# Second layer of a two-layer encoder step: the sample's projections in column tiles, split rotary scores, and one order per engine

## The chip, the cores and the metric

The kernel runs on one core of one Trainium2 chip. The metric is the device time of one execution in microseconds (us); the figure for a kernel is the median of its runs.

## What is computed

One inference step of an encoder with two layers, for a prompt of 512 rows and a sample of 32 rows that has 128 earlier positions in caches. The first layer (stick-breaking attention, 16 heads) is not touched. The second is latent attention with 8 heads, in fp32:

```python
latent, kpe = shared_kv(x, ...)               # 512 + 64 columns, kpe rotated
kv = (latent @ w_kv_b).reshape(..., 8, 256)   # per head: key part, value
k_nope, v = rms_norm(kv[..., :128], g_knope), kv[..., 128:]
qa = rms_norm(h @ w_in_b[:, :512], g_qa)
q = (qa @ w_q_b).reshape(..., 8, 192)         # per head: 128 + 64 rotary
qn = rms_norm(q[..., :128], g_qn)
qp = rope(rms_norm(q[..., 128:], g_qp), pos)
s = (qn @ k_nope.T + qp @ kpe.T) * 192 ** -0.5
p = softmax(where(mask, s, -1e30))            # 64-row chunk mask
x = x + (silu(gate) * (p @ v)) @ w_o_b
```

The sample's queries see their own 32 keys and the 128 cached ones; its keys and values need the same projections as the prompt's.

## The kernel before

Rows are handled in tiles of 128: four of the prompt, one of the sample (32 rows, the tile filled up to 128) and one of the cached latent. Every large product is made of three: weights and activations are split into a high and a low part of type fp32r (whi and wlo, lath and latl, qat 0 and 1), and `three` (lines 492 to 494) multiplies high by high, high by low and low by high.

The second layer goes over four pairs of heads. A pair's weights are 384 columns of w_q_b beside 512 of w_kv_b, in four pieces of 128 rows: SP loads a piece into raw, ScalarE writes its rounded copy to whi (line 1278), VectorE the rest to wlo (line 1921); there are two slots. A fill (`FILL_D`) projects pair 0 alone. Then three full steps run the attention of one pair while the next is projected, and a last step (`LAST_D`) runs the attention of pair 3 beside the first products with w_o_b. What a full step does stands in one list, `STEP_D`; each engine walks the same list and does its part of every entry:

- Q, K: a tile's query chunk (12 products of 384 columns) or key/value chunk (12 of 512) on TensorE into one of two PSUM banks, squares on ScalarE (lines 1583, 1586) with the values' copy (1591), sums on VectorE (2215 to 2224), the power -1/2 on GpSimd (1840). There are 11 chunks: Q of tiles 0 to 4, K of tiles 0 to 5.
- N: the norm of a chunk on VectorE (2240 for keys; 2247 to 2266 for queries with the rotation), into qn2 or kn2.
- X, Y: the transposes of a normed query (three of 128 columns: two heads and the rotary part of both) or key (two), line 1088, and the copy out of PSUM on ScalarE (1599, 1604). P is the Y of the last chunk, done in the next step.
- S: scores of one unit, and its maximum, exponential (1614). Unit 0 is the sample (lines 1101, 1103); units 1 to 8 are two heads by four query tiles, with 512, 384, 256 and 128 keys. Line 1109 multiplies the 128 plain dimensions in fp32, line 1111 the 64 rotary ones in fp32 (the two heads lie in the two halves of 128 rows), line 1113 adds the mask.
- R: the sum's reciprocal and the scaling of prob on VectorE (2283, 2285). T: transposes of prob (1123) and their copy (1632). O: the product with the values (1134, 1135, 1139) and the gate (2296).
- W: one piece of the weight split. In the last step: H splits the gated output (1638, 2302), E and F are products with w_o_b (1156 to 1158), U the sample's product with w_o_b in column tiles (1168).

SP loads a pair's weights as soon as the raw buffer's earlier pieces are split, a full step ahead.

## Time and profile before

| | us |
|---|---|
| median of 3 runs | 768.97 (768.83 to 769.12) |
| the profiled execution | 769.24 |
| its span, first to last instruction | 767.4 |
| TensorE busy in the span | 736.8 |
| VectorE busy | 433.9 |
| ScalarE busy | 323.8 |
| GpSimd busy | 118.1 |

The second layer's heads begin at about 494.6 us of the span with the fill, the three full steps begin at 526.3, 580.0 and 633.6, the last step at 687.9, and what follows its attention at 721.6. A busy time counts the records of an engine; matmul records overlap, since the next starts before the one ahead has drained. "x2" at an fp32 product is one product in two records.

### The profile page before, as it was taken

The page shows a single profiled execution, that of the slowest core. Times are in us where ns is not written, and L with a number is a line of the kernel's source. Part 1 is how long each engine was busy: PE and PEld are TensorE (multiplying, and loading weights), DVE is VectorE, ACT ScalarE, POOL GpSimd, SP SyncE. Part 2 cuts the span into 40 slices and gives each one's busy share as a digit, 9 for nine tenths or more (in the row PEclk, how much of TensorE's full clock was granted, in tenths as well). Part 3 has the DMA queues.
Part 4 walks back from the last instruction along what each step waited for, and adds up shares of the span by engine and source line. Part 5 has one row for each costly group of instructions (what it writes and reads, how often), then busy time and mean ns, then how long its engine had stood idle before and what let it go on. Part 6 is the DMA issues. An engine that isn't in the chain of part 4 may idle for free.

```text
span 767.4 us, 13646 instructions
## 1 busy us (share of the span) xinstructions
PE 736.8 (96%) x4769; PEld 609.8 (79%) x4769; DVE 433.9 (57%) x1068; ACT 323.8 (42%) x824; POOL 118.1 (15%) x184
## 2 busy tenths in 40 slices
PE   5999999999999999999999999999999999999996
PEld 4888888888888888688899799996776767665685
DVE  5637585757676767642446433185665665655433
ACT  7354444454444443324626433244443443344421
POOL 3312021111111111000112101232211111120011
PEclk9999999999999999999999999999999999999999
DMA  8441313222222222160342513220010020013303
GB/s 242 127 141 33 114 51 98 61 86 63 82 63 83 65 83 84 57 226 27 144 147 64 167 39 112 81 71 27 25 49 24 29 69 15 0 42 110 111 1 116
DMA packets 69721, 61.95 MB, mean 81 GB/s; under 512 B 7560, under 2 KB 56224, under 8 KB 69664
## 3 DMA queue, kind: packets, MB, share of 16 engines
q1 hardware_dynamic: 69664, 61.20, 25.4%
q8 instruction: 34, 0.56, 0.3%
q14 instruction: 23, 0.19, 0.1%
HBM read 51.02 MB, written 10.17 MB: 80 GB/s over the span
## 4 chain that ended last, share of the span: by engine, by line
PE 88%; DVE 5%; ACT 3%; issue 1%; POOL 1%; DMA 1%; SPq 0%; DVEq 0%; POOLq 0%; ACTq 0%
PE bank L492 17%; PE bank L494 16%; PE bank L493 16%; PE bank L793 3%; PE bank L827 3%; PE bank L803 3%; PE bank L837 2%; PE bank L1111 2%; PE bank L1139 2%; PE bank L839 2%; PE bank L838 2%; PE bank L1156 2%; PE bank L1158 2%; PE bank L1157 2%; PE bank L1109 2%; PE bank L705 2%
## 5 line engine op out<-in xcount | busy, mean ns | idle before, releaser
L492 PE MATMUL bank<-whi,hthi 128*128 128x384 f32 (+3 forms) x376 | 130.2, 346 | 1.2 <-DVE lat L2163 0.8
L494 PE MATMUL bank<-whi,htlo 128*128 128x384 f32 (+3 forms) x376 | 125.4, 334 | 0.0
L493 PE MATMUL bank<-wlo,hthi 128*128 128x384 f32 (+3 forms) x376 | 125.4, 334 | 0.0
L492 PEld LDWEIGHTS bank<-whi,hthi 128*128 128x128 f32 x376 | 70.7, 188 | 6.8 <-issue 4.3
L492 PE MATMUL bank<-hthi,whi 128*128 128x272 f32 x256 | 75.2, 294 | 0.0
L1274 ACT ACTIVATE whi<-raw,g_col 128x512 fp32r<-128x512 f32 (+2 forms) x104 | 65.3, 686 | 19.7 <-PE bank L839 15.6
L494 PE MATMUL bank<-hthi,wlo 128*128 128x272 f32 x256 | 73.5, 287 | 0.0
L493 PE MATMUL bank<-htlo,whi 128*128 128x272 f32 x256 | 73.5, 287 | 0.0
L1917 DVE SCALAR_TENSOR_TENSOR wlo<-raw,g_col,whi 128x512 fp32r<-128x512 f32 (+2 forms) x104 | 68.6, 708 | 6.6 <-ACT whi L1274 6.5
L493 PEld LDWEIGHTS bank<-wlo,hthi 128*128 128x128 f32 x376 | 70.9, 189 | 1.5
L494 PEld LDWEIGHTS bank<-whi,htlo 128*128 128x128 f32 x376 | 70.6, 188 | 1.7
L1766 POOL TENSOR_TENSOR rstd<-msq,neg_half 128x4 f32<-128x4 f32 x32 | 36.1, 1129 | 220.1 <-DVE msq L1967 220.1
L1840 POOL TENSOR_TENSOR rstd<-msq,neg_half 128x2 f32<-128x2 f32 (+1 forms) x44 | 36.9, 838 | 153.3 <-DVE msq L2224 153.3
L2022 DVE TENSOR_TENSOR_SCAN left<-stay,seen 128x512 f32<-128x512 f32 (+3 forms) x64 | 52.3, 818 | 2.2 <-ACT stay L1387 2.1
L492 PEld LDWEIGHTS bank<-hthi,whi 128*128 128x128 f32 x256 | 48.1, 188 | 1.3 <-issue 1.2
L493 PEld LDWEIGHTS bank<-htlo,whi 128*128 128x128 f32 x256 | 48.2, 188 | 0.0
L494 PEld LDWEIGHTS bank<-hthi,wlo 128*128 128x128 f32 x256 | 48.1, 188 | 0.0
L2027 DVE TENSOR_TENSOR wgt<-left 128x512 f32<-128x512 f32 (+4 forms) x72 | 34.0, 473 | 22.7 <-PE bank L803 20.4
L1407 ACT ACTIVATE wt<-bank 128x512 f32<-128x512 f32 (+3 forms) x64 | 27.1, 443 | 44.6 <-PE bank L803 44.6
L1614 ACT ACTIVATE prob<-bank,neg_max 128x512 f32<-128x512 f32 (+4 forms) x36 | 18.4, 512 | 56.3 <-DVE neg_max L2277 56.3
L492 PE MATMUL bank<-whi,lath 128*128 128x512 f32 x96 | 39.4, 410 | 0.0
L1921 DVE TENSOR_TENSOR wlo<-raw,whi 128x1024 fp32r<-128x1024 f32 (+1 forms) x28 | 32.0, 1164 | 12.4 <-ACT whi L1278 12.4
(220 smaller groups left out, 1534.3 us busy)
## 6 DMA issues: line engine op xcount, KB each, us to landing
raw<-in_w_in_a SPq DMA_DIRECT2D x64, 256.0 KB, 3.7
raw<-in_w_in_b SPq DMA_DIRECT2D x24, 256.0 KB, 3.6
raw<-in_w_o_a SPq DMA_DIRECT2D x16, 256.0 KB, 3.0
raw<-in_w_kv_b SPq DMA_DIRECT2D x16, 256.0 KB, 2.9
raw<-in_w_o_b SPq DMA_DIRECT2D x16, 256.0 KB, 3.4
raw<-in_w_q_b SPq DMA_DIRECT2D x16, 192.0 KB, 2.4
x_in<-in_x_prompt SPq DMA_DIRECT2D x4, 512.0 KB, 5.3
out<-qkn SPq DMA_DIRECT2D x8, 256.0 KB, 2.4
```

What stands on the lines that cost most here:

```text
L492: eng.matmul(dst, st[0], mv[0], start=(k == 0), stop=False)
L493: eng.matmul(dst, st[0], mv[1], start=False, stop=False)
L494: mm = eng.matmul(dst, st[1], mv[0], start=False, stop=(k == n - 1))
L793: pe.matmul(SCR[(par + u) % 2][:, 0:(i + 1) * P], qkt[r, par, 0, i * P:(i + 1) * P], qkt[r, par, 1, 0:(i + 1) * P], start=True, stop=True) ...
L1274: last = nc.scalar.activation(hi, w, ACT.Copy, scale=scale)
L1407: nc.scalar.activation(wt[:, i % 2, 0:i + 1, h, :], TRB[ub][:, 0:(i + 1) * P].rearrange("p (j c) -> p j c", j=i + 1), ACT.Copy).then_inc(s ...
L1766: nc.gpsimd.tensor_tensor(rstd[:, sl, :], msq[:, sl, :], neg_half[:, :], ALU.pow).then_inc(s_rs, 1)
L1840: nc.gpsimd.tensor_tensor(rstd[:, sl, 0:w], msq[:, sl, 0:w], neg_half[:, 0:w], ALU.pow).then_inc(s_rs2, 1)
L1917: last = v.scalar_tensor_tensor(out=lo, in0=w, scalar=scale, in1=hi.bitcast(F32), op0=ALU.mult, op1=ALU.subtract)
L1921: v.tensor_tensor(wlo[slot][:, c], raw[:, c], whi[slot][:, c].bitcast(F32), ALU.subtract).then_inc(s_lo, 1)
L2022: v.tensor_tensor_scan(out=left[0:r, ub, SEQ - n:SEQ][:, ::-1], data0=back, data1=mask[:, ::-1], initial=1.0, op0=ALU.mult, op1=ALU.max).t ...
L2027: v.tensor_tensor(wgt[0:r, ub, 0:n], left[0:r, ub, SEQ - n + 1:SEQ + 1], left[0:r, ub, SEQ - n:SEQ], ALU.subtract).then_inc(s_wgt, 1)
```

## The change

The sample's rows no longer pass as a tile through the split products. Its latent and query activations are kept unsplit in `smp_t` (32 columns per row block), and a new chunk "B" multiplies them with the unsplit weights in raw, in fp32: `sample_d` makes 28 products, each into 32 of the bank's 128 partitions, so that keys of two heads and plain queries of two heads stand in four groups of 32 rows, and the rotary queries and the values beside them. One norm (`sample_norm_d`) serves the four groups, and a turn "Z" of two transposes brings them to their places. Chunks Q4 and K4 are gone: 10 chunks instead of 11. Since B reads raw, SP loads the next weights only after it.

The rotary score is made of split operands: the keys as krh and krl (made once, in the latent stage), the query's high and low parts (`rope_hi` on ScalarE, entry "V"; `rope_lo` on GpSimd) stacked in 128 rows per head. Two fp32r products then cover all four combinations. A query's turn has four transposes and two copies.

STEP_D becomes three lists, one each for TensorE, ScalarE and VectorE (GpSimd follows the third). FILL_D has the new entries and its weight splits later; in LAST_D W stands behind the last T. The rest moves buffers.

```diff
-CD = TT + LT
-CHUNKS = [(w, t) for t in range(LT) for w in "QK" if (w, t) != ("Q", TT)]
+CHUNKS = [("B", NT)] + [(w, t) for t in range(NT) for w in "QK"] + [("K", TT)]
+CD = len(CHUNKS)
 CHUNK_D = {s: n for n, s in enumerate(CHUNKS)}
-TURN = {"Q": "X", "K": "Y"}
-STEP_D = [("Q", 0), ("P", 5), ("N", 0), ("K", 0), ("S", 0), ("N", 1), ("R", 0), ("Q", 1), ("X", 0), ("S", 1),
-          ("N", 2), ("Y", 0), ("R", 1), ("T", 0), ("K", 1), ("S", 2), ("N", 3), ("W", 0), ("R", 2), ("O", 0),
-          ("T", 1), ("Q", 2), ("S", 3), ("X", 1), ("N", 4), ("R", 3), ("K", 2), ("Y", 1), ("Q", 3), ("T", 2),
-          ("S", 4), ("N", 5), ("W", 1), ("R", 4), ("T", 3), ("X", 2), ("S", 5), ("N", 6), ("R", 5), ("T", 4),
-          ("K", 3), ("N", 7), ("Y", 2), ("S", 6), ("W", 2), ("R", 6), ("O", 1), ("T", 5), ("X", 3), ("Q", 4),
-          ("S", 7), ("R", 7), ("N", 8), ("T", 6), ("K", 4), ("Y", 3), ("N", 9), ("W", 3), ("S", 8), ("R", 8),
-          ("T", 7), ("K", 5), ("X", 4), ("N", 10), ("T", 8), ("Y", 4), ("O", 2)]
+TURN = {"B": "Z", "Q": "X", "K": "Y"}
+SQ, SK = NT + 1, NT + 1
+def chunk(n):
+    return CHUNKS[n]
+def turn(n):
+    return TURN[CHUNKS[n][0]], CHUNKS[n][1]
+PE_D = [chunk(0), ("P", TT), chunk(1), ("S", 0), ("S", 1), turn(0), chunk(2), ("T", 0), ("S", 2),
+        ("T", 1), turn(1), chunk(3), ("O", 0), ("S", 3), ("T", 2), turn(2), chunk(4), ("S", 4), ("T", 3), 
+        chunk(5), turn(3), ("T", 4), ("S", 5), ("O", 1), turn(4), chunk(6), ("S", 6), ("T", 5), turn(5), chunk(7), ("S", 7),
+        ("T", 6), turn(6), ("S", 8), chunk(8), ("T", 7), ("T", 8), turn(7), chunk(9), turn(8), ("O", 2)]
+ACT_D = [chunk(0), ("P", TT), chunk(1), ("S", 0), turn(0), ("S", 1), chunk(2), ("T", 0), ("V", 0), ("W", 0),
+         ("S", 2), ("T", 1), turn(1), chunk(3), ("S", 3), ("T", 2), turn(2), ("W", 1), ("V", 1), chunk(4), ("S", 4),
+         ("T", 3), chunk(5), turn(3), ("T", 4), ("W", 2), ("S", 5), ("V", 2), turn(4), chunk(6), ("T", 5), ("S", 6),
+         turn(5), chunk(7), ("T", 6), ("S", 7), turn(6), ("S", 8), ("W", 3), ("V", 3), chunk(8), ("T", 7), ("T", 8),
+         turn(7), chunk(9), turn(8)]
+DVE_D = [chunk(0), ("N", 0), ("S", 0), chunk(1), ("R", 0), ("S", 1), ("N", 1), ("R", 1), chunk(2), ("S", 2), ("N", 2),
+         ("W", 0), ("R", 2), chunk(3), ("O", 0), ("S", 3), ("N", 3), ("R", 3), chunk(4), ("S", 4), ("N", 4), ("R", 4),
+         ("W", 1), chunk(5), ("S", 5), ("N", 5), ("R", 5), ("O", 1), ("W", 2), chunk(6), ("S", 6), ("N", 6), ("R", 6),
+         chunk(7), ("S", 7), ("S", 8), ("N", 7), ("R", 7), ("R", 8), chunk(8), ("N", 8), ("W", 3), chunk(9), ("N", 9),
+         ("O", 2)]
...
 FILL_D = []
-for _j, _chunk in enumerate(CHUNKS):
-    FILL_D.append(_chunk)
+for _j in range(CD):
+    FILL_D.append(chunk(_j))
     if _j:
         FILL_D.append(("N", _j - 1))
+    if _j > 2:
+        FILL_D.append(turn(_j - 3))
     if _j in (2, 4, 6, 8):
-        FILL_D.append(("W", (_j - 2) // 2))
-    if _j > 2:
-        FILL_D.append((TURN[CHUNKS[_j - 3][0]], CHUNKS[_j - 3][1]))
-FILL_D += [("N", CD - 1)] + [(TURN[CHUNKS[_j][0]], CHUNKS[_j][1]) for _j in (CD - 3, CD - 2)]
+        FILL_D.append(("V", _j // 2 - 1))
+    if _j in (5, 7, 8, 9):
+        FILL_D.append(("W", (5, 7, 8, 9).index(_j)))
+FILL_D += [("N", CD - 1), turn(CD - 3), turn(CD - 2)]
...
-          ("R", 7), ("E", 5), ("F", 2), ("T", 6), ("S", 8), ("R", 8), ("W", 0), ("F", 3), ("T", 7), ("H", 6), ("F", 4),
-          ("F", 5), ("T", 8), ("E", 6), ("F", 6), ("O", 2)]
+          ("R", 7), ("E", 5), ("F", 2), ("T", 6), ("S", 8), ("R", 8), ("F", 3), ("T", 7), ("H", 6), ("F", 4),
+          ("F", 5), ("T", 8), ("W", 0), ("E", 6), ("F", 6), ("O", 2)]
...
+                if m:
+                    sp.wait_ge(s_proj2, CD * (m - 1) + 1)
...
+                    if g == G_OB:
+                        sp.wait_ge(s_proj2, CD * (MP - 1) + 1)
...
+            def sample_d(q, par):
+
+                b = chunk_bank(q, par, 0)
+                chunk_free(q, 0)
+                for k in range(KL):
+                    pe.wait_ge(s_raw[k], raw_count(G_D + q))
+                    w = raw[:, k * WD:(k + 1) * WD]
+                    for j, c0 in enumerate((WQ, WQ + NOPE + VD, 0, QK)):
+                        pe.matmul(b[j * SMP:(j + 1) * SMP, 0:P], smp_t[:, j // 2, k, :], w[:, c0:c0 + P],
+                                  start=(k == 0), stop=(k == KL - 1), skip_group_check=True)
+                for k in range(KL):
+                    w = raw[:, k * WD:(k + 1) * WD]
+                    ropes = w[:, 0:WQ].rearrange("p (h d) -> p h d", h=2)[:, :, NOPE:QK]
+                    for j, (m, mv) in enumerate(((1, ropes), (0, w[:, WQ + NOPE:WQ + NOPE + VD]),
+                                                 (0, w[:, WD - VD:WD]))):
+                        mm = pe.matmul(b[j * SMP:(j + 1) * SMP, P:2 * P], smp_t[:, m, k, :], mv,
+                                       start=(k == 0), stop=(k == KL - 1), skip_group_check=True)
+                mm.then_inc(s_proj2, 1)
...
-                c = CHUNK_D["Q" if what == "X" else "K", t]
+                c = CHUNK_D[{"Z": "B", "X": "Q", "Y": "K"}[what], t]
+                if what == "Z":
+                    pe.wait_ge(s_nrm2, SQ * q + 1)
+                    pe.wait_ge(s_dve2, CD * q + c + 1)
+                    if begun(CD * q + c):
+                        pe.wait_ge(s_xev2, CD * q + c)
+                    pe.transpose(XB[:, 0:P], qn2[:, 1, 0:P], ident[:, :])
+                    pe.transpose(XB[:, P:P + SMP], qn2[0:SMP, 1, P:2 * P], ident[0:SMP, 0:SMP]).then_inc(s_xp2, 1)
+                    return
                 if what == "X":
-                    pe.wait_ge(s_nrm2, TT * q + t + 1)
+                    pe.wait_ge(s_dve2, CD * q + c + 1)
+                    pe.wait_ge(s_qlo, NT * q + t + 1)
                 else:
                     pe.wait_ge(s_dve2, CD * q + c + 1)
                 if begun(CD * q + c):
                     pe.wait_ge(s_xev2, CD * q + c)
-                src, n = (qn2, 3) if what == "X" else (kn2, 2)
+                src, n = (qn2, 4) if what == "X" else (kn2, 2)
                 for m in range(n):
                     mm = pe.transpose(XB[:, m * P:(m + 1) * P], src[:, t % 2, m * P:(m + 1) * P], ident[:, :])
...
-                        pe.matmul(b[o, 0:SKEY], q2t[:, par, h, SEQ:TOK], k2t[:, par, h, SEQ:KEYS],
+                        pe.matmul(b[o, 0:SKEY], q2n[:, par, h, SEQ:TOK], k2t[:, par, h, SEQ:KEYS],
                                   start=True, stop=False)
-                        mm = pe.matmul(b[o, 0:SKEY], q2t[r, par, 2, SEQ:TOK], kpet[r, SEQ:KEYS],
+                        mm = pe.matmul(b[o, 0:SKEY], q2s[r, par, :], kpet[r, :],
                                        start=False, stop=True)
                     mm.then_inc(s_score2, 1)
                     return
                 h, i = UNIT_D[u]
-                r = slice(h * ROPE, (h + 1) * ROPE)
-                pe.matmul(b[:, 0:(i + 1) * P], q2t[:, par, h, i * P:(i + 1) * P], k2t[:, par, h, 0:(i + 1) * P],
+                pe.matmul(b[:, 0:(i + 1) * P], q2n[:, par, h, i * P:(i + 1) * P], k2t[:, par, h, 0:(i + 1) * P],
                           start=True, stop=False)
-                pe.matmul(b[:, 0:(i + 1) * P], q2t[r, par, 2, i * P:(i + 1) * P], kpet[r, 0:(i + 1) * P],
-                          start=False, stop=True)
+                for key in (krh, krl):
+                    pe.matmul(b[:, 0:(i + 1) * P], qr[par][:, h, i * P:(i + 1) * P], key[:, 0:(i + 1) * P],
+                              start=False, stop=key is krl)
...
+                    pe.wait_ge(s_dve2, CD * p + 1)
...
+                if what == "B":
+                    if begun(CD * q + c - 1):
+                        act.wait_ge(s_mean2, CD * q + c - 1)
+                    nc.scalar.activation(sqd[:, 0:P], b[:, 0:P], ACT.Square, accum_out=ssq[:, c % 2, 0:1])
+                    for h in range(2):
+                        r = slice(P + h * ROPE, P + (h + 1) * ROPE)
+                        last = nc.scalar.activation(sqd[0:SMP, r], b[0:SMP, r], ACT.Square,
+                                                    accum_out=ssq[0:SMP, c % 2, 2 + h:3 + h])
+                    last.then_inc(s_act2, 1)
+                    return
...
+                if what == "Z":
+                    for dst, c0 in ((k2t, 0), (q2n, 2 * SMP)):
+                        nc.scalar.activation(dst[:, par, :, SEQ:TOK], XB[:, c0:c0 + 2 * SMP].rearrange(
+                            "p (m c) -> p m c", m=2), ACT.Copy)
+                    nc.scalar.activation(q2s[:, par, :], XB[:, P:P + SMP], ACT.Copy).then_inc(s_xev2, 1)
+                elif what == "X":
+                    cols = slice(t * P, (t + 1) * P)
+                    nc.scalar.activation(qr[par][:, :, cols], XB[:, 2 * P:4 * P].rearrange("p (m c) -> p m c", m=2),
+                                         ACT.Copy)
...
+            def rope_hi(q, t):
+
+                act.wait_ge(s_nrm2, SQ * q + t + 2)
+                nc.scalar.activation(rope_part(t % 2, 0).bitcast(F32R),
+                                     pe_tmp2[:, 0, :].rearrange("p (h d) -> p h d", h=2), ACT.Copy).then_inc(s_qhi, 1)
...
-            for m in range(2):
-
-                pool.wait_ge(s_latm, TT)
-                nc.gpsimd.memset(qat[m][:, KL * TOK:QFLAT].bitcast(F32), 0.0).then_inc(s_zeros_d, 1)
...
+            def rope_lo(q, t):
+
+                pool.wait_ge(s_qhi, NT * q + t + 1)
+                nc.gpsimd.tensor_tensor(rope_part(t % 2, 1), pe_tmp2[:, 0, :].rearrange("p (h d) -> p h d", h=2),
+                                        rope_part(t % 2, 0), ALU.subtract).then_inc(s_qlo, 1)
...
+                if t == NT:
+                    dve.wait_ge(s_latx, i + 1)
+                    v.tensor_copy(smp_t[:, 0, :, :], bank[4][:, :].rearrange("p (k c) -> p k c", k=KL)[:, :, 0:SMP]
+                                  ).then_inc(s_lat_lo, 1)
+                    return
+                dve.wait_ge(s_lat_hi, i)
+                v.tensor_tensor(turned(latt[1], lat_slot(t), P), bank[4][:, :].rearrange("p (k c) -> p k c", k=KL),
+                                turned(latt[0], lat_slot(t), P).bitcast(F32), ALU.subtract).then_inc(s_lat_lo, 1)
+                if t < NT:
+                    c = slice(t * P, (t + 1) * P)
+                    dve.wait_ge(s_kpet_e, i + 1)
+                    v.tensor_tensor(krl[:, c], bank[5][:, 0:P], krh[:, c].bitcast(F32), ALU.subtract).then_inc(s_krl, 1)
...
+                if what == "B":
+                    dve.wait_ge(s_act2, CD * q + c + 1)
+                    v.tensor_scalar(msq[0:SMP, sl, 2:4], ssq[0:SMP, sl, 2:4], 1.0 / ROPE, EPS, ALU.mult,
+                                    ALU.add).then_inc(s_sum2, 1)
+                    v.tensor_scalar(msq[:, sl, 0:1], ssq[:, sl, 0:1], 1.0 / NOPE, EPS, ALU.mult,
+                                    ALU.add).then_inc(s_mean2, 1)
+                    return
...
+            def sample_norm_d(q, par, sl, b):
+
+                r = slice(0, SMP)
+                n3 = 3 * SQ * q
+                if begun(NT * q):
+                    dve.wait_ge(s_qlo, NT * q)
+                for h in range(2):
+                    last = v.scalar_tensor_tensor(out=pe_tmp2[r, 0, h * ROPE:(h + 1) * ROPE],
+                                                  in0=b[r, P + h * ROPE:P + (h + 1) * ROPE],
+                                                  scalar=rstd[r, sl, 2 + h:3 + h],
+                                                  in1=g_q[r, NOPE:QK], op0=ALU.mult, op1=ALU.mult)
+                last.then_inc(s_rope2, 1)
+                v.scalar_tensor_tensor(out=qn2[:, 1, 0:P], in0=b[:, 0:P], scalar=rstd[:, sl, 0:1], in1=g_heads[:, :],
+                                       op0=ALU.mult, op1=ALU.mult)
+                for h in range(2):
+                    last = v.tensor_copy(v2[r, par, h, NT, :], b[(h + 1) * SMP:(h + 2) * SMP, P:2 * P])
+                last.then_inc(s_dve2, 1)
...
+                v.tensor_tensor(qn2[r, 1, P:2 * P], pe_tmp2[r, 1, :], pe_tmp2[r, 2, :], ALU.add).then_inc(s_nrm2, 1)
...
+                if begun(NT * q + t):
+                    dve.wait_ge(s_qlo, NT * q + t)
...
-                v.tensor_tensor(qn2[:, t % 2, 2 * NOPE:WQ], pe_tmp2[:, 1, :], pe_tmp2[:, 2, :],
-                                ALU.add).then_inc(s_nrm2, 1)
+                v.tensor_tensor(pe_tmp2[:, 0, :], pe_tmp2[:, 1, :], pe_tmp2[:, 2, :], ALU.add).then_inc(s_nrm2, 1)
```

## Rows read from the trace of the kernel before

**Rows 1.** The page: busy time of an engine; the TensorE clock in 40 slices.

```profile
PE 736.8 (96%) x4769; PEld 609.8 (79%) x4769; DVE 433.9 (57%) x1068; ACT 323.8 (42%) x824; POOL 118.1 (15%) x184
PEclk9999999999999999999999999999999999999999
```

**Rows 2.** Busy by stretch, engines PE, PEld, DVE, ACT, POOL: fill, second step.

```profile
494.55:526.29 31.74, 30.34 (x160) 26.35 (x158) 23.51 (x84) 13.07 (x32) 9.46 (x12) 1.00 0.19 59
...
585.20:638.90 53.70, 52.12 (x255) 38.20 (x254) 32.84 (x115) 21.29 (x59) 9.21 (x11) 1.00 0.12 40
```

**Rows 3.** TensorE timeline, second full step: start, length, line, tiles, shape, count.

```profile
601.59 0.48 PE L492 MATMUL bank<-whi,lath 128*128 128x512 f32 x1
...
604.42 0.38 PE L1088 MATMUL bank<-ident,kn 128*128 128x128 f32 x2
604.55 0.42 PE L492 MATMUL bank<-whi,qat 128*128 128x384 f32 x1
...
607.37 0.48 PE L1111 MATMUL bank<-kpet,q2t 64*128 64x128 f32 x2
607.78 0.23 PE L1113 MATMUL bank<-chunk_mask,ident_b 128*128 128x128 bf16 x1
...
618.94 0.49 PE L1088 MATMUL bank<-ident,qn 128*128 128x128 f32 x3
619.19 0.42 PE L492 MATMUL bank<-whi,qat 128*128 128x384 f32 x1
...
621.38 0.59 PE L1109 MATMUL bank<-k2t,q2t 128*128 128x256 f32 x2
```

**Rows 4.** The chain that ended last: start, time to the next piece; 512, 384, 256.

```profile
590.30 1.05 PE bank L1111 x2
...
595.37 0.84 PE bank L1111 x2
...
600.72 0.62 PE bank L1111 x2
```

**Rows 5.** TensorE timeline, last step: the sample's product in column tiles.

```profile
699.26 1.95 PE L1168 MATMUL bank<-raw,sg 128*32 128x128 f32 x64
701.14 0.49 PE L1109 MATMUL bank<-k2t,q2t 128*128 128x128 f32 x2
```

**Rows 6.** TensorE timeline, latent stage: fp32r products of 256 columns after a transpose.

```profile
409.80 0.36 PE L492 MATMUL bank<-whi,hthi 128*128 128x256 f32 x1
410.00 0.28 PE L493 MATMUL bank<-wlo,hthi 128*128 128x256 f32 x1
410.12 0.28 PE L494 MATMUL bank<-whi,htlo 128*128 128x256 f32 x1
```

**Rows 7.** Waits of TensorE, whole span: total us, times, longest.

```profile
PE bank L1123 <- DVE prob L2285: 4.5, 6, 1.1
```

**Rows 8.** Groups by shape, first full step: total busy, mean ns, idle before.

```profile
L2252 DVE SCALAR_TENSOR_TENSOR qn<-bank,rstd,g_q 128x128 f32<-128x128 f32 x10 | 3.0, 343 | 0.0
...
L2277 DVE TENSOR_REDUCE neg_max<-bank 128x1 f32<-128x512 f32 x2 | 1.4, 690 | 0.9 <-PE bank L1113 0.9
...
L1614 ACT ACTIVATE prob<-bank,neg_max 64x160 f32<-64x160 f32 x1 | 0.4, 390 | 0.2 <-DVE neg_max L2277 0.2
...
L1840 POOL TENSOR_TENSOR rstd<-msq,neg_half 128x4 f32<-128x4 f32 x5 | 5.0, 1007 | 22.0 <-DVE msq L2224 22.0
```

**Rows 9.** TensorE timeline, end of the fill: a query's turn, and its wait.

```profile
524.86 0.52 PE L1088 MATMUL bank<-ident,qn 128*128 128x128 f32 x3 [0.90 <-ACT k2t L1604]
```

**Rows 10.** Timeline of the last step's end, VectorE and TensorE.

```profile
718.18 1.23 DVE L1921 TENSOR_TENSOR wlo<-raw,whi 128x1024 fp32r<-128x1024 f32 x1 [0.53 <-ACT whi L1278]
...
720.11 0.47 PE L1156 MATMUL bank<-whi,ghi 128*128 128x512 f32 x1 [1.31 <-issue]
```

**Rows 11.** DMA issues of the weight loads, 480 to 700 us.

```profile
DMA to landing us min/median/max: 2.3/2.8/3.8
```

**Rows 12.** The chain that ended last: the sample's score product.

```profile
585.27 0.39 PE bank L1101 x2
```

More of the change, by code:

```diff
@@ L1064, in query_d @@
                 three(pe, chunk_bank(q, par, c)[:, 0:WQ], [
-                    ([acol(qat[m], k, t) for m in range(2)],
+                    ([acol(qat[m], k, t, SEQ) for m in range(2)],
                      [(whi, wlo)[m][slot][:, k * WD:k * WD + WQ] for m in range(2)]) for k in range(KL)],
-                    piece(q + G_D, KL) if c == 0 else None).then_inc(s_proj2, 1)
+                    piece(q + G_D, KL) if c == 1 else None).then_inc(s_proj2, 1)
             def keyval_d(q, par, t):
@@ L1173, in step_d @@
             def step_d(p, par, att=True, ahead=True):
-                for what, n in order_d(p):
+                for what, n in order_d(p, PE_D):
                     if what in AHEAD:
@@ L1841, in rms_d @@
                                         ALU.pow).then_inc(s_rs2, 1)
+            def rope_lo(q, t):
+                pool.wait_ge(s_qhi, NT * q + t + 1)
+                nc.gpsimd.tensor_tensor(rope_part(t % 2, 1), pe_tmp2[:, 0, :].rearrange("p (h d) -> p h d", h=2),
+                                        rope_part(t % 2, 0), ALU.subtract).then_inc(s_qlo, 1)
             def step_d(p, par, ahead=True):
-                for what, n in order_d(p):
-                    if what in "QK" and ahead:
+                for what, n in order_d(p, DVE_D):
+                    if what in "BQK" and ahead:
                         rms_d(p + 1, 1 - par, what, n)
+                    elif what == "N" and ahead and CHUNKS[n][0] == "Q":
+                        rope_lo(p + 1, CHUNKS[n][1])
             step_d(-1, 1)
@@ L2233, in norm_d @@
                 dve.wait_ge(s_act2, CD * q + c + 1)
-                before = CD * q + (CHUNK_D[what, t - 2] + 1 if t > 1 else 0)
+                if what == "B":
+                    before = CD * (q - 1) + CHUNK_D["Q", NT - 1] + 1
+                elif t > 1:
+                    before = CD * q + CHUNK_D[what, t - 2] + 1
+                else:
+                    before = CD * q + (1 if (what, t) == ("Q", 1) else 0)
                 if begun(before):
@@ L2304, in step_d @@
             def step_d(p, par, att=True, ahead=True):
-                for what, n in order_d(p):
+                for what, n in order_d(p, DVE_D):
                     if what == "W":
@@ L2311, in step_d @@
                         split_piece(g, n, g % 2, COLS[g])
-                    elif what in "QK" and ahead:
+                    elif what in "BQK" and ahead:
                         sums_d(p + 1, 1 - par, what, n)
```

161 lines of the change are left out of this document (102 added, 59 removed).

## The prediction, made before the changed kernel was run

> **What bounds the kernel now.** First the page: TensorE is busy 96% of the 767.4 us span and its clock row shows full speed throughout [rows 1]. Then the busy table by stretch: the fill (first pair of heads projected, no attention) has 30.3 of 31.7 us on TensorE; a full step (attention of one pair, projection of the next) 52.1 of 53.7, VectorE 32.8, ScalarE 21.3, GpSimd 9.2 [rows 2]. So TensorE sets the time of every stretch the change touches, and the question is how many TensorE microseconds leave and whether the other engines, in their new orders, hand over in time. A record's length overlaps the next one's, so I cost an item by the distance between starts in the TensorE timeline.
>
> **Removed from TensorE.** For each of the four pairs, the query chunk and the key/value chunk of the sample tile: a query chunk runs from 619.19 to 621.38, 2.19 us; a key/value chunk from 601.59 to 604.42, 2.83 [rows 3]. Their turns go too: three transposes 0.25 us (618.94 to 619.19), two 0.13 (604.42 to 604.55) [rows 3]. Together 5.40 us per pair.
>
> The fp32 rotary product of 64 rows costs, start to next start, 1.05, 0.84 and 0.62 us at 512, 384 and 256 columns [rows 4] and 0.41 at 128 (607.37 to 607.78) [rows 3]; each occurs twice per pair. In its place stand two 128-row products of split operands. Their rate is that of the projections: (2.83 - 0.08)/12 = 0.229 us at 512, (2.19 - 0.08)/12 = 0.176 at 384, and at 256 columns 0.20 for the first after another kind (409.80 to 410.00), then 0.12 [rows 3, 6], so an entry costs 0.08. New prices: 0.54, 0.43 and 0.32; gains 0.51, 0.41 and 0.30. At 128 columns no row shows this type. Below: the 256-column rate carried on, 2 x 0.06 + 0.08 = 0.20. Above: both products at the price of the present one without its 0.08 entry, 2 x 0.33 = 0.66. I take the middle, 0.43, as no change. Per pair the gain is 2 x 1.22 = 2.4, between 2.0 and 2.9.
>
> The product that goes is 64 rows deep between neighbours of 128. "Mode switching requires drain" says the Trainium skill (TensorEngine Tiling (Array Packing), Key Properties); that speaks for the rotary edit and against the sample chunk below, which goes into 32-column tiles and out again. The rule names no time; the 0.08 us entry above is this case's nearest price, and by it the two switches make 0.16 per pair, a change of under 1 us in the whole sum.
>
> **Added to TensorE.** The sample chunk "B": 28 fp32 products of 32 stationary and 128 moving columns, in groups of four (q and k parts) and three (rotary and v) for each of four row blocks. The kernel has its like: line 1168 does 32 such products in groups of four, from 699.26 to 701.14, 1.88 us [rows 5], so 0.235 a group. Eight groups: 1.88, with an entry 2.0. Its turn "Z" is two transposes, 0.15. The four query turns get a fourth transpose: the third costs 0.25 - 0.13 = 0.12, so 4 x 0.1 = 0.4. Added per pair: 2.55.
>
> **TensorE sum.** A full step: -5.40 - 2.4 + 2.55 = -5.25 us. Bounds from the 128-column product: -4.8 and -5.7.
>
> **Can the others keep up?** All these are estimates from the groups by shape. ScalarE gains about 4.5 us a step (three squares with sums for B, three copies for Z, a second copy per query turn, four rotary halves "V") and drops 1.8: 24 of 48 us. VectorE drops a query chunk's operations (3.2) and a key chunk's (1.3), gains about 2.6: 31 of 48. GpSimd adds four subtractions. None is near full, so only order matters. I walked the three lists from the start of B with the row times. TensorE: B to 2.0, P 2.15, Q0 4.35, S0 5.9, S1 7.4, Z, K0 10.4, T0, S2 11.8, then T1. ScalarE squares B in three pieces (0.39 each, as the small exponential [rows 8]) to 3.2; VectorE's means 0.35; GpSimd's power 1.01 [rows 8] to 4.6; VectorE's N0, seven small operations near 0.3 [rows 8], to 6.6; then S0's maximum, Q0's sums (0.9), R0, S1's maximum (0.69 [rows 8]) to 9.0, N1 to 10.7, R1 to 11.4. T1 at 11.8 just finds its input. X0 needs V0 on ScalarE (11.9) and the GpSimd subtraction: not in the trace, between 0.3 (the smallest pieces here) and the power's 1.01, nearer the middle, 0.7. So X0 starts at 12.6, about 0.4 late. In the middle of the step each handoff has a whole chunk (2 to 3 us) to spare. At the end X3 waits again for V3 and its subtraction, 0.3, and T8 0.2. New idle about 1.0 us. Now a step loses 1.6: all six waits for "prob" (4.5 us, longest 1.1 [rows 7]) lie in the three full steps, where one shared order puts the weight split ahead of the scaling. Gain 0.5 a step.
>
> What waits behind the new waits: on ScalarE, V waits for VectorE's rotary sum with a weight split and the next exponential queued behind it; on GpSimd the subtraction waits for V with the next chunk's power behind it; VectorE's norm of the next query tile waits for that subtraction (one buffer), but comes over 4 us after it in the walk. On SP the load of the next pair's weights now waits for B, with all later weight loads behind it. B ends 2 us into a step, landing takes 2.3 to 3.8 us from issue [rows 11], eight issues about 4 us more: the last piece lies there at about 10, and the first split stands at about 12 on ScalarE, the last at 39. Hidden; if the first piece landed later than 12, each us would push the exponentials behind it and so T2.
>
> **The ends.** Fill: chunks and turns lose 5.0 and gain 2.5 as above without the rotary part, so -2.5. But its last weight split now stands on ScalarE between the last turns, where the turn already waits 0.90 for the copy [rows 9]; V3, W2 and W3 push the last two turns by about 1.4 us in my walk. Net -1.1, bounds 0 and -2.5. Last step: rotary -2.4; S1's exponential and R1 then come about 0.5 late for T1, since VectorE also makes the split output there; W0 moves behind T8, so VectorE's 1.23 us split no longer precedes the split output that TensorE waits 1.31 us for [rows 10]: -1.2. Net -3.1, bounds -1.5 and -4.1. In the latent stage a 0.3 us key split per tile is added on VectorE beside TensorE's projections: 0, at worst +0.5.
>
> Sum: 3 x (-5.25 - 0.5) = -17.3, fill -1.1, last step -3.1: **-21.5 us**. The profiled execution took 769.24 us, its span 767.4; the median is 768.97, 0.27 lower. 769.24 - 21.5 - 0.3 = **747.4 us**.
>
> **Rivals.**
> - *The handoffs bind* (chance 0.17). The orders turn out tighter than my walk: T1, X0, X3 and T8 each lose 1 us more, and the fill gains nothing: 3 x 4 + 1.1 = 13 less gained, 760 us; at half of it 754. For: VectorE serves norm, maximum and scaling in one queue, and T1's margin is 0.4. Against: in the row of a full step VectorE is 61% busy [rows 2]. The Trainium skill says that tiling speeds up TensorE but not the emptying of PSUM, which can become the bottleneck (TensorEngine Tiling (Array Packing), PSUM Bottleneck): that is this rival's direction, B costing 2 us on TensorE and about 6 on the engines that empty it.
> - *The split rotary product is no cheaper* (0.05): all four widths at today's price: 9.8 less gained, 757 us. Against: [rows 3, 6].
> - *Slower: the 32-column products run one after another* (0.04). The sample's small score products do: two records, 0.39 us each [rows 12]. 28 x 0.39 = 10.9 instead of 2.0 would give +8.9 for each of four pairs, 35.6: 783 us. It decides from 28 x 0.27, where B costs 5.4 us more than I take and the whole gain is gone. Against: line 1168, same shape and same grouping, 0.059 each [rows 5].
>
> **How the numbers follow.** Forecast, TensorE still the bound: 0.74, spread 742 to 752 (the 128-column price 3 x 0.5 + 0.5, fill 1.4, last step 1.3, idle 0.5 a step either way). Range 741 to 757: it takes in the milder half of the first rival. A change of 0.2%, 1.5 us, is about what this kernel's measurement can tell from none. Faster 0.94, same 0.02, slower 0.04.
>
> **What would show it.** Full steps of 47.5 to 48.5 us; B under 2.2 us; two rotary records of about 0.23 us at 512 columns; TensorE waits per step of about 1 us, at X0 and X3 rather than at "prob"; the 1.31 us wait in the last step gone. Wrong it would be if steps stay above 50 us with TensorE waiting for ScalarE or GpSimd, or if B takes several us.

## The result, and the profile of the changed kernel

The changed kernel takes 739.77 us (739.68 to 740.14, four runs) beside 769.05 (768.83 to 769.17) for the kernel before on the same chip: a ratio of 0.9621, 95% interval 0.9604 to 0.9637. It is faster, as forecast, by 29.3 us; the forecast was 21.5, and the time lies 1.2 us below the lower end of the range. The profiled execution took 739.68 us, its span 737.9.

In the page of the changed kernel TensorE is as full as before and has 26.2 us less work [rows 1]:

```profile
PE 710.6 (96%) x4901; PEld 600.8 (81%) x4901; DVE 429.1 (58%) x1054; ACT 329.1 (45%) x870; POOL 122.8 (17%) x194
```

The busy table by stretch, columns as in [rows 2]: fill, second full step, last step, what follows its attention.

```profile
494.93:525.13 30.20, 27.75 (x191) 23.95 (x191) 21.52 (x79) 13.99 (x43) 10.64 (x15) 1.00 0.19 63
...
571.06:617.00 45.94, 45.56 (x288) 35.85 (x287) 31.53 (x110) 22.88 (x71) 10.38 (x14) 1.00 0.12 41
...
663.26:692.79 29.53, 28.12 (x195) 20.17 (x195) 14.99 (x38) 13.74 (x36) 1.77 (x6) 1.00 0.37 120
692.79:737.90 45.11, 38.69 (x225) 31.16 (x223) 17.75 (x27) 9.78 (x22) 4.58 (x13) 0.96 0.20 72
```

Stretch by stretch against the kernel before:

| stretch | before, us | after, us | change | forecast |
|---|---|---|---|---|
| fill | 31.7 | 30.2 | -1.5 | -1.1 |
| three full steps | 161.4 | 138.1 | -23.3 | -17.3 |
| last step | 33.9 | 29.5 | -4.3 | -3.1 |
| after its attention | 45.8 | 45.1 | -0.7 | 0 |
| ahead of the fill | 494.55 | 494.93 | +0.4 | 0 |

So three quarters of the surplus is in the full steps: 45.94 us each, not 47.5 to 48.5. Within one, TensorE stands still for 0.38 us (45.94 - 45.56), where it was 1.58 [rows 2].

Two units in the TensorE timeline (start, length, line, tiles, shape), 512 and 128 columns, each up to the item behind it. L1187 is the plain product, L1190 the two split rotary ones, L1192 the mask:

```profile
594.98 1.02 PE L1187 MATMUL bank<-k2t,q2n 128*128 128x512 f32 x2
595.44 0.80 PE L1190 MATMUL bank<-krh,qr 128*128 128x512 f32 x1
596.08 0.40 PE L1190 MATMUL bank<-krl,qr 128*128 128x512 f32 x1
596.32 0.23 PE L1192 MATMUL bank<-chunk_mask,ident_b 128*128 128x128 bf16 x1
596.38 2.38 PE L1219 MATMUL bank<-wt,v 128*128 128x512 f32 x8
...
606.90 0.39 PE L1187 MATMUL bank<-k2t,q2n 128*128 128x128 f32 x2
...
607.30 0.23 PE L1192 MATMUL bank<-chunk_mask,ident_b 128*128 128x128 bf16 x1
607.34 0.48 PE L537 MATMUL bank<-whi,lath 128*128 128x512 f32 x1
```

The first takes 1.40 us from its start to the next item, the second 0.44. The starts inside a unit don't divide it by product (0.46 us for the plain fp32 product of 512 columns, where e2 below has 0.86), so a unit is read as a whole. At 384 and 256 columns it is 1.07 and 0.73 (601.57 to 602.64, 605.61 to 606.34). The unit of 512 columns in the kernel before:

```profile
589.28 1.02 PE L1109 MATMUL bank<-k2t,q2t 128*128 128x512 f32 x2
590.23 1.12 PE L1111 MATMUL bank<-kpet,q2t 64*128 64x512 f32 x2
591.28 0.23 PE L1113 MATMUL bank<-chunk_mask,ident_b 128*128 128x128 bf16 x1
591.35 0.39 PE L1088 MATMUL bank<-ident,kn 128*128 128x128 f32 x2
```

There the four widths took 2.07, 1.64, 1.22 and 0.80. That is 2.09 us less per head and 4.2 per pair, against 2.4 in the forecast.

The sample chunk B and its turn Z, same view:

```profile
571.06 1.08 PE L1119 MATMUL bank<-raw,smp_t 128*32 128x128 f32 x32
...
572.94 0.44 PE L1167 MATMUL bank<-ident,kn 128*128 128x128 f32 x2
...
578.47 0.28 PE L1155 MATMUL bank<-ident,qn 128*128 128x128 f32 x1
578.68 0.24 PE L1156 MATMUL bank<-ident,qn 32*128 32x32 f32 x1
578.85 0.50 PE L537 MATMUL bank<-whi,lath 128*128 128x512 f32 x1
```

B is 1.88 us long, as its like in [rows 5]; Z is 0.38. The waits of TensorE from the fill to the end of the last step (total us, times, longest):

```profile
PE bank L1167 <- ACT k2t L1704: 1.6, 1, 1.6
PE bank L1202 <- DVE prob L2458: 1.5, 4, 0.6
PE bank L1167 <- ACT q2n L1700: 0.8, 1, 0.8
...
PE bank L1236 <- issue: 0.3, 1, 0.3
```

The first and the third are at the end of the fill (1.61 and 0.84 us). No full step has a wait for a query's turn; "prob" costs each of the three 0.3 us, and the last step 0.6. The 1.31 us in the last step [rows 10] is 0.3.

### The profile page after: what moved, and what is told of

Same layout as the page of the kernel before. It is cut to its first block, busy times and chain, and to the rows that moved or that the text cites. A ratio compares the mean times of both kernels' runs of the same rounds, so it can differ in the third digit from the quotient of the medians.

```text
span 737.9 us, 13956 instructions
## 1 busy us (share of the span) xinstructions
PE 710.6 (96%) x4901; PEld 600.8 (81%) x4901; DVE 429.1 (58%) x1054; ACT 329.1 (45%) x870; POOL 122.8 (17%) x194
## 4 chain that ended last, share of the span: by engine, by line
PE 87%; DVE 6%; ACT 3%; issue 1%; POOL 1%; DMA 1%; SPq 0%; DVEq 0%; POOLq 0%; ACTq 0%
PE bank L537 16%; PE bank L539 16%; PE bank L538 15%; PE bank L842 3%; PE bank L876 3%; PE bank L852 3%; PE bank L886 2%; PE bank L888 2%; PE bank L887 2%; PE bank L1219 2%; PE bank L1236 2%; PE bank L1187 2%; PE bank L1238 2%; PE bank L1237 2%; PE bank L754 2%
## 5 line engine op out<-in xcount | busy, mean ns | idle before, releaser
L1944 POOL TENSOR_TENSOR rstd<-msq,neg_half 128x4 f32<-128x4 f32 (+1 forms) x40 | 34.2, 855 | 88.5 <-DVE msq L2359 76.1
L537 PE MATMUL bank<-whi,lath 128*128 128x512 f32 x80 | 33.1, 414 | 0.0
L886 PE MATMUL bank<-whi,gthi 128*128 128x512 f32 x80 | 32.9, 411 | 0.0
```

Source lines behind the costliest of these rows:

```text
L537: eng.matmul(dst, st[0], mv[0], start=(k == 0), stop=False)
L886: pe.matmul(b, st[0], mv[0], start=(k == 0), stop=False)
L1944: nc.gpsimd.tensor_tensor(rstd[:, sl, 0:w], msq[:, sl, 0:w], neg_half[:, 0:w], ALU.pow).then_inc(s_rs2, 1)
```

## The experiments

The question was where the surplus of some 8 us comes from. My theory after the comparison: the old product of 64 rows cost more than its own row showed, because TensorE goes from 128 rows to 64 and back in every unit. The rival: the number format alone, fp32 to fp32r, is worth more than I took.

**e1 and e2: number format and depth apart.** The changed kernel with one fp32 rotary product in place of the two split ones, over the 64 rows of the high parts (e1) or over all 128 rows (e2, `[0:P]`):

```diff
-                for key in (krh, krl):
-                    pe.matmul(b[:, 0:(i + 1) * P], qr[par][:, h, i * P:(i + 1) * P], key[:, 0:(i + 1) * P],
-                              start=False, stop=key is krl)
+                pe.matmul(b[:, 0:(i + 1) * P], qr[par][0:ROPE, h, i * P:(i + 1) * P].bitcast(F32),
+                          krh[0:ROPE, 0:(i + 1) * P].bitcast(F32), start=False, stop=True)
```

> The changed kernel with the two split rotary products of each unit replaced by one fp32 product of 64 rows (the high parts only; the low parts of keys and queries are left out of the scores). Everything else stays, the splitting and the four transposes too. Theory A (the whole rotary pitch, and a switch of the array between 128 and 64 rows that also lengthens the product ahead): units go back from 1.40, 1.07, 0.73, 0.44 us to 2.07, 1.65, 1.22, 0.80 at 512 to 128 columns, 4.2 us per pair, 16.8 in all: 756.5 us. Theory B (the prices of my forecast, 2.44 us per pair): 9.8 in all, 749.6 us. Theory C (the surplus lies in the new orders of the engines, not in the product): at most 9.8, with the waits of TensorE unchanged, and full steps that stay near 48.4 us.

> As the run with 64 rows, but the one fp32 product takes all 128 rows (high and low query parts against the high key parts; the low key parts are left out). Same columns and number format as with 64 rows, only the depth differs. Theory A (row switch costs): no switch, so some 0.15 to 0.17 us less per unit than with 64 rows, 32 units, about 5 us faster than that run, near 751 to 752 us; the plain product ahead keeps its short distance (0.46 us at 512 columns from its second record's view). Theory B (only columns and passes count): the same time as with 64 rows within 1 us.

e1 took 754.17 us (0.9811, interval 0.9794 to 0.9827), e2 746.40 (0.9701, 0.9686 to 0.9716). The unit of 512 columns in TensorE's timeline, first of e1, then of e2:

```profile
601.88 1.02 PE L1187 MATMUL bank<-k2t,q2n 128*128 128x512 f32 x2
602.84 1.12 PE L1189 MATMUL bank<-krh,qr 64*128 64x512 f32 x2
...
603.96 2.38 PE L1218 MATMUL bank<-wt,v 128*128 128x512 f32 x8
```

```profile
598.53 1.02 PE L1187 MATMUL bank<-k2t,q2n 128*128 128x512 f32 x2
599.39 1.02 PE L1189 MATMUL bank<-krh,qr 128*128 128x512 f32 x2
...
600.31 2.38 PE L1218 MATMUL bank<-wt,v 128*128 128x512 f32 x8
```

With 64 rows the plain product ahead takes 0.96 us instead of 0.86, the rotary one 1.05 instead of 0.86, the unit 2.08 instead of 1.78. The difference of 0.30 is nearly the same at 384 columns (1.65, 1.35), 256 (1.22, 0.92) and 128 (0.28), so it doesn't go with the columns. That fits a charge at the passage from 128 rows to 64 and back. Whether the 0.19 is such a charge or belongs to any product of 64 rows isn't shown; the 0.10 on the product ahead is one of the passage.

The first layer of the kernel before has that 0.10 too: there the split product of 384 columns ahead of two 64-row ones takes 0.27 us (57.90 to 58.17) instead of 0.17. Those two products of 512 columns, one in each half of the 128 rows, take 1.06 us together (58.17 to 59.23), as much as one rotary product alone: the two heads' rotary products back to back might have been cheaper, which no run tried.

The times need the clock beside them. The second full step of e1; then of e2 a stretch at the start of the first step, the first full step and the second (columns as in [rows 2], the granted clock third from the end):

```profile
576.04:625.34 49.30, 49.30 (x287) 35.66 (x286) 31.25 (x110) 22.63 (x71) 10.36 (x14) 1.00 0.12 38
```

```profile
524.62:528.04 3.42, 3.16 (x48) 2.64 (x51) 1.64 (x4) 0.50 (x2) 0.26 (x1) 0.50 0.00 0
525.47:573.95 48.48, 48.31 (x288) 37.40 (x287) 31.54 (x110) 24.51 (x73) 10.37 (x14) 0.97 0.12 39
573.95:621.20 47.25, 47.09 (x287) 36.39 (x286) 31.58 (x110) 22.84 (x71) 10.35 (x14) 1.00 0.12 40
```

Both profiled executions have 3.4 us at a granted clock of 0.50 (TensorE's lower level, 1.2 GHz) where the first step begins, and that step is 1.2 us longer than the second; the changed kernel's has none there. So the second steps are compared: 49.30, 47.25 and 45.94. Depth is worth 2.05 us a step; by units it would be 2.4 to 2.5, and the other 0.4 is lost in e2 just ahead of its last transposes (614.86 and 615.52), where e1 has no such gap. The format alone, from e2 to the changed kernel, is worth 1.3 a step; by units it would be (1.78 - 1.40) + (1.35 - 1.07) + (0.92 - 0.73) + (0.48 - 0.44) = 0.89 per head, 1.8 a step. The 6.6 us between the two medians hold the clock too: the one execution of e2 with a mean granted clock of 0.999 took 744.41, 4.6 more than the changed kernel. So the depth is worth more than the format, and e1 lies by Theory A, not by B or C. The Trainium skill has the rule, "Mode switching requires drain" (TensorEngine Tiling (Array Packing), Key Properties), without a figure; the trace agrees in that the passage costs time, 0.10 us on the product ahead and 0.19 on the one of 64 rows. That it is a drain no run shows.

**e10: depth alone, in the kernel before.**

```diff
-                r = slice(h * ROPE, (h + 1) * ROPE)
+                r = slice(0, P)
```

> The kernel before, whose rotary product of each score unit is fp32 over 64 rows: it is taken over all 128 rows (both heads' queries against both copies of the keys, so the scores are another sum), in the same four passes over as many columns. Theory A, the switch between 128 and 64 rows costs 0.30 us per unit, as between e1 and e2: 32 units make 9 us, less what the waits take back, so 760 to 762 us, with 1.78 us instead of 2.07 from a unit's first product to the next item at 512 columns. Theory B, the switch costs only where split products are around it: 768 us or more.

762.71 us (0.9918, 0.9903 to 0.9933), 6.2 less than before and a little short of the lower gain of Theory A. The unit of 512 columns, and then the largest of TensorE's waits in the heads:

```profile
553.69 1.02 PE L1109 MATMUL bank<-k2t,q2t 128*128 128x512 f32 x2
554.55 1.02 PE L1111 MATMUL bank<-kpet,q2t 128*128 128x512 f32 x2
555.41 0.22 PE L1113 MATMUL bank<-chunk_mask,ident_b 128*128 128x128 bf16 x1
```

```profile
PE bank L1123 <- DVE prob L2285: 7.3, 6, 1.7
```

The mask starts 1.72 us after the unit, where it was 2.00 before (589.28 to 591.28), at 384 columns 1.29 against 1.58. 32 units of 0.29 are 9.3 us, and the waits for "prob" grew from 4.5 [rows 7] to 7.3: 9.3 - 2.8 = 6.5, and the spans differ by 6.4 (767.4 and 761.0). So the 64 rows have the same price in the kernel before, where no split rotary product exists; its neighbours in the unit are the same as in e1. Longer waits behind VectorE took 2.8 us of the gain back in the old order.

**e5: do column tiles run beside one another?** All 28 products of B into the same 32 partitions, and likewise in the second loop:

```diff
-                        pe.matmul(b[j * SMP:(j + 1) * SMP, 0:P], smp_t[:, j // 2, k, :], w[:, c0:c0 + P],
+                        pe.matmul(b[0:SMP, 0:P], smp_t[:, j // 2, k, :], w[:, c0:c0 + P],
...
```

> The changed kernel with all 28 products of each sample chunk written into the first 32 partitions of the bank, so that none can run beside another in the array; the sample's projections are thereby not computed, all else is. Theory (four column tiles run at once: in the changed kernel 28 products take 1.88 us, a product alone 0.235): B takes 28 x 0.235 = 6.6 us, 4.7 more for each of four pairs, 18.8 in all: 758.6 us. Rival (the grouping gives nothing, a small fp32 product costs 0.07 us by itself): no change, 739.8.

756.92 us (0.9852, 0.9837 to 0.9867), 17.2 more than the changed kernel. B in TensorE's timeline:

```profile
579.59 3.68 PE L1119 MATMUL bank<-raw,smp_t 128*32 128x128 f32 x32
...
585.83 0.44 PE L1167 MATMUL bank<-ident,kn 128*128 128x128 f32 x2
```

6.24 us instead of 1.88: 0.22 a product instead of 0.067. Four pairs make 17.4. So a product in one group costs as much as a full fp32 product of 128 columns, 0.23 in e2 (611.29 to 611.52). This rival of the prediction had its mechanism right, and the case was not the one that happened; nor would it have been slower than before, since I had priced a serial product at 0.39 by the small score products [rows 12].

**e3 and e4: the ends.** Two parts of the change alone, in the kernel before. e3 moves W of the last step behind its last T; e4 lays the blocks of ghi and glo 512 columns apart instead of 544, as the changed kernel has them.

```diff
-          ("R", 7), ("E", 5), ("F", 2), ("T", 6), ("S", 8), ("R", 8), ("W", 0), ("F", 3), ("T", 7), ("H", 6), ("F", 4),
-          ("F", 5), ("T", 8), ("E", 6), ("F", 6), ("O", 2)]
+          ("R", 7), ("E", 5), ("F", 2), ("T", 6), ("S", 8), ("R", 8), ("F", 3), ("T", 7), ("H", 6), ("F", 4),
+          ("F", 5), ("T", 8), ("W", 0), ("E", 6), ("F", 6), ("O", 2)]
```

> The kernel before with one edit: in the last step the first piece of the weight split stands behind the last transposes of prob. My sum: the 1.31 us wait of TensorE in the last step goes to about 0.1, 1.2 us faster, 767.8 us. Rival: the split then comes late for the second half of the output product or the wait only moves to the next product: no change, 769.0.

```diff
-                st = [acol(ghi, k, t), acol(glo, k, t)]
+                st = [acol(ghi, k, t, SEQ), acol(glo, k, t, SEQ)]
...
-                nc.scalar.activation(ghi[:, K * TOK:K * TOK + SEQ], sg[:, K, 0:SEQ], ACT.Copy).then_inc(s_go_hi, 1)
+                nc.scalar.activation(ghi[:, K * SEQ:(K + 1) * SEQ], sg[:, K, 0:SEQ], ACT.Copy).then_inc(s_go_hi, 1)
...
-                c = slice(K * TOK, K * TOK + SEQ)
+                c = slice(K * SEQ, (K + 1) * SEQ)
```

> The kernel before with one edit: the split gated output lies in blocks of 512 columns instead of 544, as in the changed kernel. The changed kernel's stretch behind the attention is 0.7 us shorter, and its output products start every 0.227 us instead of 0.232. Theory: the layout does it: 0.7 us faster, 768.3, with a distance of 0.227. Rival: it comes from elsewhere (transfers, or the other engines' work in that stretch): no change, 769.0, distance 0.232.

e3 took 767.82 us (0.9985, 0.9976 to 0.9994), e4 768.17 (0.9990, 0.9981 to 0.9999): 1.0 and 0.7 us less. In e3 the wait of [rows 10] is now

```profile
719.11 0.47 PE L1156 MATMUL bank<-whi,ghi 128*128 128x512 f32 x1 [0.27 <-issue]
```

For e4, the first and last starts of a run of 20 products with w_o_b, which in the kernel before goes from 728.15 to 732.79:

```profile
727.76 0.39 PE L1157 MATMUL bank<-wlo,ghi 128*128 128x512 f32 x1
...
732.29 0.39 PE L1156 MATMUL bank<-whi,ghi 128*128 128x512 f32 x1
```

That is 4.64 us before and 4.53 in e4, 0.232 and 0.2265 a product. Over the some 150 such products behind the last step that is 0.8 us; the table's fourth line shows 0.7.

**e6 and e8: one order for all engines.** The change has a list for each engine. e6 gives the changed kernel one list in the manner of the old one, and e8 one list merged from its three:

```diff
-PE_D = [chunk(0), ("P", TT), chunk(1), ("S", 0), ("S", 1), turn(0), chunk(2), ("T", 0), ("S", 2),
...
+STEP_D = [("B", NT), ("P", TT), ("Q", 0), ("N", 0), ("S", 0), ("Z", NT), ("K", 0), ("N", 1), ("V", 0),
+           ("R", 0), ("X", 0), ("S", 1), ("Q", 1), ("N", 2), ("Y", 0), ("R", 1), ("T", 0), ("K", 1), ("S", 2),
...
+PE_D = ACT_D = DVE_D = STEP_D
```

> The changed kernel with one order shared by all engines in the full steps, made by hand from the former list (the sample chunk first, weight splits at the former places ahead of the scaling), in place of the three lists. Theory (the orders are worth the waits that they removed): the former waits of 1.4 to 1.7 us a step for prob come back, against 0.3 now: 3 to 5 us slower, 743 to 745. Rival (the faster step itself would starve under a shared order): each step near 50 us, 752 or more. Second rival (the orders are worth nothing): 739.8 within 1 us.

> The kernel after, with one list of steps for TensorE, ScalarE and VectorE, as in e6, but built from the kernel's own three: chunks, splits and transposes stand as far apart as there (the list of TensorE differs from ScalarE's in three pairs that are one place apart, and the norms are put in where VectorE has them). Theory A, it is the positions that cost 106 us in e6, a transpose less than two chunks behind its chunk: this one stays within 1% of the kernel after, 739 to 747 us, with no wait for a transpose over 1 us in the steps. Theory B, one list for three engines costs by itself (each engine stops where another does): 760 us or more, with waits of several us in each step.

e6 took 845.85 us (1.1003, 1.0986 to 1.1020): the rival said 752 or more with steps near 50 us, and they took 80. The waits of TensorE in its heads and its second full step (columns as in [rows 2]):

```profile
PE bank L1161 <- issue: 37.7, 12, 4.6
PE bank L1161 <- DVE kn L2403: 19.3, 12, 2.4
PE bank L1149 <- DVE qn L2383: 6.0, 3, 2.0
```

```profile
607.21:687.31 80.10, 57.10 (x288) 43.13 (x287) 31.40 (x108) 23.57 (x71) 10.40 (x14) 0.84 0.07 24
```

All twelve turns of a query and all twelve of a key (three steps of four) wait, since a turn stands one chunk behind its own: 63 us with Z. The granted clock is 0.84 in that step, so TensorE is for part of the time at the lower of its two levels (1.2 GHz), behind waits of up to 4.6 us, and its products take longer too: it is busy 57.1 us where the changed kernel's second step has 45.6. Such surpluses make 36 us in the three steps, most of the other 43.

e8 took 741.36 us (739.63 to 742.14; 0.9645, 0.9630 to 0.9660), and its profiled execution has the changed kernel's span within 0.1 (737.8) and a full step of

```profile
571.02:617.00 45.98, 45.60 (x291) 35.89 (x293) 31.42 (x110) 22.53 (x71) 10.38 (x14) 1.00 0.13 41
```

The 1.6 us between the medians go with the clock: the other three executions of e8 took 741.08 to 742.14 at a mean granted clock of 0.996 to 0.997, the profiled one 739.63 at 0.998. Theory A holds: what counts is the distance from a chunk to its norm and turn, about two chunks; one list with the same distances does as well as three. The lists of e6 and e8 differ in other places too, but e6's 63 us of waits all stand at the turns.

**e7 and e9: a better end of the fill.** In the changed kernel X3 waits 1.61 us for ScalarE's copy L1704 and Y3 0.84 for L1700. ScalarE there, and TensorE's two turns:

```profile
521.43 0.93 ACT L1360 ACTIVATE whi<-raw 128x896 fp32r<-128x896 f32 x1
...
522.79 0.38 ACT L1704 ACTIVATE k2t<-bank 128x256 f32<-128x256 f32 x1
523.06 0.96 ACT L1360 ACTIVATE whi<-raw 128x896 fp32r<-128x896 f32 x1
523.99 0.38 ACT L1698 ACTIVATE qr<-bank 128x256 fp32r<-128x256 f32 x1
```

A split stands ahead of each copy. e7 puts the splits earlier in the fill; e9 puts the last two behind it. Both also put H0 ahead of S0 in the last step.

```diff
-    if _j in (5, 7, 8, 9):
-        FILL_D.append(("W", (5, 7, 8, 9).index(_j)))
+    if _j in (4, 5, 6, 7):
+        FILL_D.append(("W", (4, 5, 6, 7).index(_j)))
...
```

```diff
-    if _j in (5, 7, 8, 9):
-        FILL_D.append(("W", (5, 7, 8, 9).index(_j)))
-FILL_D += [("N", CD - 1), turn(CD - 3), turn(CD - 2)]
+    if _j in (5, 7):
+        FILL_D.append(("W", (5, 7).index(_j)))
+FILL_D += [("N", CD - 1), turn(CD - 3), turn(CD - 2), ("W", 2), ("W", 3)]
...
```

> The changed kernel with two moves: in the fill the four weight splits stand at chunks 4 to 7 instead of 5, 7, 8, 9, so none lies between the last turns; in the last step the first split of gated output stands ahead of the first scores instead of behind their scaling. Theory: the waits at the fill's end (1.61 and 0.84 us) fall to some 0.9 and 0.45, as in the kernel before, and the 0.60 us wait for prob in the last step goes: 1.7 us faster, 738.1. Rival: the splits hold up the rotary halves earlier in the fill and the gain is lost there: 739.8.

> The kernel after with two moves: in the fill the last two pieces of the split of kv_b go behind the last transposes' copies (the first step's key chunk, some 5 us later, is their first reader), and in the last step the first head's own work stands ahead of the first scores. Theory A, the two waits at the end of the fill (1.61 and 0.84 us) are ScalarE's, which does the splits (0.93 and 0.96 us) ahead of the copies that free the bank: they fall to about 0.7 and 0.3, and the time is 738.0 (1.4 less from the fill, 0.4 from the last step). Theory B, the waits come from the squares and norms of the last chunk: no more than 0.3 us less, 739.5. Theory C, the splits now make the first step late: 741 or more, with a wait in front of its first key chunk.

e7 took 744.01 us (0.9671, 0.9658 to 0.9684), 4.2 more than the changed kernel. TensorE's waits for a key's copy (total, times, longest), and a stretch from the end of the fill into the first step:

```profile
PE bank L1167 <- ACT k2t L1704: 3.4, 2, 2.6
```

```profile
525.97:532.80 6.83, 5.99 (x67) 4.64 (x65) 1.12 (x6) 2.06 (x10) 0.54 (x2) 0.50 0.03 4
```

The wait ahead of X3 grew to 2.59 and a new one of 0.78 came: the earlier splits hold up the norms on VectorE and so V3 (524.42, where it was 521.21), behind which the last copies queue. Then the granted clock is 0.50, the 1.2 GHz level, for 6.8 us, after waits of 2.59 and 0.84 us; B takes 3.57 us there instead of 1.88, and the first step is 2.2 us longer than the second. The fill is 2.4 us longer than in the changed kernel. The length of the waits alone doesn't decide the clock: in the changed kernel's profiled execution it stays at 1.00 after 1.61 and 0.84, in those of e1 and e2 the same two waits, with only the turns' transposes between them, come with the 3.4 us at 0.50 shown above. What else decides it, no run here shows.

e9 took 738.93 us (738.68 to 740.04; 0.9612, 0.9599 to 0.9625), the lowest time of all, but 0.8 from the changed kernel's and with intervals that overlap: not settled as better. Its profile shows half of Theory A:

```profile
PE bank L1202 <- DVE prob L2458: 1.1, 4, 0.3
PE bank L1167 <- ACT k2t L1704: 0.9, 1, 0.9
PE bank L1167 <- ACT q2n L1700: 0.8, 1, 0.8
```

X3's wait fell from 1.6 to 0.9, near the 0.7 worked out, and the 0.6 us wait of the last step to 0.2. Y3's stayed: in the changed kernel X3's transposes end at 523.95, the split ahead of their copies at 524.02, so the wait is the time of X3's own transposes and copies, not the split's. The first step is not late: 45.92 us.

## Why the prediction was right and where it failed

**The step that failed is the price of the rotary edit**: 2.4 us per pair with bounds of 2.0 and 2.9, measured 4.2. Per head it was 1.22 and is 2.09, so 0.87 is missing, in three places.
- *The product ahead, 0.40.* I compared the rotary products alone. The plain product in front of a 64-row one takes 0.10 longer (0.95 at 512 columns before, 0.86 in e2), four times a head. The prediction named the switch and gave it 0.08 us and "under 1 us in the whole sum", and it did so for the pair's two passages, into B and out of it, and not for the 32 units; e1 and e2 put it at 0.30 a unit, of which only the 0.19 on the old product itself was in the price I read from [rows 4].
- *The entry, 0.23.* I charged the new pair 0.08 at its start, read from [rows 6], where the product before was a transpose. In a unit the three lengths add up without one: 1.34 us from L1187 to the mask at 512 columns is 0.86 + 2 x 0.24, and 384 and 256 columns come out the same way. That is 0.06 to 0.08 for each of three widths.
- *128 columns, 0.25.* I took the middle, 0.43, between a rate carried on (0.20) and today's price (0.66). The unit gives 0.40 - 0.22 = 0.18 for the pair, at the lower bound: the rate does carry on. The row of the same number type was the nearer one, and I should have taken it.

Eight heads make 7.0 us, nearly the whole miss.

**The idle time** was the second miss. I gave a full step 0.5 us from the waits; it was 1.2 (1.58 to 0.38). The walk was close but pessimistic at two links: the power after B starts 1.28 us behind B's end where I had 1.55, and the GpSimd subtraction took 0.46, not 0.7. Its end, 583.49, lies 0.10 ahead of X0's start at 583.59:

```profile
583.03 0.46 POOL L1950 TENSOR_TENSOR qn<-pe_tmp,qn 128x128 f32<-128x128 f32 x1 [3.52 <-ACT qn L1711]
```

So the margin is small, as the first rival said, but it held, and nothing bound in the middle of the step. e6 shows what that rival costs when the distances are wrong.

**Of the other terms** B came out at 1.88 (2.0 forecast), the fill at -1.5 (-1.1; its 5.0 for "chunks and turns" left out the turns' 0.4, and its waits grew by 1.1, not 1.4), the moved W at -1.0 alone in e3 (-1.2). Z was 0.38, not 0.15: its second transpose is of 32 rows. In the last step the rest is again the rotary term, 1.7 more than forecast; the wait for "prob" took 0.6 where 0.5 stood, and some 0.2 is not located. The tail's 0.7 came from the block distance of ghi, which I had among the moved buffers at no price (e4). The rotary and idle terms, B, Z and the fourth transposes together make 0.4 us a step more than the 7.8 measured; that remainder is not located.

**The range** was too narrow on the side of the gain. Every bound was the bound of an item that I had on the list; the cost that I had not looked at, on the neighbour of the removed product, had none. Executions with a lower mean clock took some 2 us more in e8; with one of those the time would have lain inside the range, by luck, and the price of the rotary edit would have been as wrong. The rivals were all on the other side: the handoffs bind, the split is no cheaper, the column tiles run in series. The third is refuted by e5, the second by e2, the first by the waits of the changed kernel.

## What to carry to other kernels

Price a removed instruction by the distance over its neighbours, from the item ahead of it to the item behind it, not by its own row; a product of another depth charges the one in front. Where work is handed over three times between engines, what counts is how many chunks lie between the steps, and one list can hold that as well as three. Take the lower level of the clock into account before a wait is lengthened: in e7 the waits grew by 1.8 us and the span by 4.5. And read the granted clock of both profiles before two times are subtracted: it made 1.2 us of e2's first step.
